# Expert products in plain fp32 with row numbers two chunks ahead, in a two-block transformer kernel

**Trace summary.** One profiled execution on the slowest core, in us unless ns is written; L12 is line 12 of the kernel. 1 busy time (PEld: TensorE's weight loads), 2 busy tenths in 40 slices (PEclk: granted clock), 3 DMA queues, 4 the chain that ended last, 5 costly groups with the idle time before them and its releaser, 6 DMA issues.

```text
span 2819.4 us, 32379 instructions
## 1 busy us (share of the span) xinstructions
PE 2615.2 (93%) x12030; PEld 2142.5 (76%) x12030; DVE 1486.1 (53%) x2352; ACT 1085.5 (39%) x1762; POOL 131.7 (5%) x151
## 2 busy tenths in 40 slices
PE   7999989999999999999999999999999995877885
PEld 5777877888877778888888787788867884666664
DVE  5445554444464466634444636566544454766765
ACT  5445333222244543432222333433333223655653
POOL 1000000000000000000000000200000010111111
PEclk9999999999999999999999899999999997989987
DMA  5212443323222123342322212121122242878784
GB/s 171 83 60 68 161 142 98 101 90 103 90 89 76 60 68 98 119 141 92 101 90 93 75 60 96 55 75 60 46 64 98 79 149 112 290 281 296 282 287 165
DMA packets 154359, 335.74 MB, mean 119 GB/s; under 512 B 12562, under 2 KB 59794, under 8 KB 153616
## 3 DMA queue, kind: packets, MB, share of 16 engines
q1 hardware_dynamic: 142496, 287.62, 30.6%
q0 software_dynamic: 9456, 38.33, 4.1%
q10 hardware_dynamic: 2304, 8.39, 0.7%
HBM read 318.51 MB, written 23.10 MB: 121 GB/s over the span
## 4 chain that ended last, share of the span: by engine, by line
PE 72%; issue 15%; DVE 6%; ACT 4%; DMA 2%; POOLq 1%; POOL 0%; SPq 0%; ACTq 0%; DVEq 0%
PE bank L816 21%; PE bank L818 20%; PE bank L817 20%; PE bank L1154 2%; DVE wlo L1932 2%; ACT whi L1419 2%; PE bank L1181 2%; PE bank L974 1%; POOLq L690 1%; PE bank L998 1%; DMA raw<-in_w_out 1%; PE bank L838 1%; PE bank L1168 1%; DMA x<-in_x 1%; ACT p L1712 1%
## 5 line engine op out<-in xcount | busy, mean ns | idle before, releaser
L1932 DVE TENSOR_TENSOR wlo<-raw,whi 128x2048 fp32r<-128x2048 f32 (+2 forms) x177 | 399.3, 2258 | 546.2 <-ACT whi L1419 545.7
L816 PE MATMUL bank<-whi,nThi 128*128 128x512 f32 (+1 forms) x1408 | 586.8, 417 | 10.2 <-DVE wlo L1932 9.6
L1419 ACT ACTIVATE whi<-raw 128x2048 fp32r<-128x2048 f32 (+2 forms) x177 | 333.6, 1888 | 608.5 <-PE bank L818 583.8
L818 PE MATMUL bank<-whi,nTlo 128*128 128x512 f32 (+1 forms) x1408 | 557.2, 396 | 0.0
L817 PE MATMUL bank<-wlo,nThi 128*128 128x512 f32 (+1 forms) x1408 | 555.9, 395 | 0.0
L816 PEld LDWEIGHTS bank<-whi,nThi 128*128 128x128 f32 x1408 | 280.1, 199 | 81.9 <-issue 23.9
L816 PE MATMUL bank<-nThi,whi 128*128 128x512 f32 x864 | 341.5, 395 | 0.7 <-DVE nTlo L1960 0.7
L818 PE MATMUL bank<-nThi,wlo 128*128 128x512 f32 x864 | 338.1, 391 | 0.0
L817 PE MATMUL bank<-nTlo,whi 128*128 128x512 f32 x864 | 337.9, 391 | 0.0
L818 PEld LDWEIGHTS bank<-whi,nTlo 128*128 128x128 f32 x1408 | 279.4, 198 | 56.6
L817 PEld LDWEIGHTS bank<-wlo,nThi 128*128 128x128 f32 x1408 | 281.0, 200 | 46.0
(11 more groups left out here) (413 smaller groups left out, 3815.0 us busy)
## 6 DMA issues: line engine op xcount, KB each, us to landing
raw<-in_w_in SPq DMA_DIRECT2D x144, 512.0 KB, 4.6
rawx<-in_w SPq DMA_DIRECT2D x96, 512.0 KB, 4.9
raw<-in_w SPq DMA_DIRECT2D x96, 512.0 KB, 7.6
raw<-in_w_ffn_in SPq DMA_DIRECT2D x88, 512.0 KB, 4.5
raw<-in_w_ffn_out SPq DMA_DIRECT2D x44, 512.0 KB, 4.0
raw<-in_w_out SPq DMA_DIRECT2D x24, 512.0 KB, 4.8
raw<-in_w_gate SPq DMA_DIRECT2D x24, 512.0 KB, 4.3
y_rows<-ysb ACTq DMA_DIRECT2D x16, 512.0 KB, 3.3
```

The source lines that it names most:

```text
L816: nc.tensor.matmul(o, lh, rh, start=first, stop=False)
L818: return nc.tensor.matmul(o, ll, rh, start=False, stop=last)
L1419: return nc.scalar.activation(whi[:, s, 0:width], raw[:, s, 0:width], ACT.Copy)
L1932: return v.tensor_tensor(wlo[:, s, 0:width], raw[:, s, 0:width], whi[:, s, 0:width].bitcast(F32), ALU.subtract)
```

**Starting point.**

| What | Value |
|---|---|
| Time, median of 3 runs | 2818.22 us (2817.06 to 2818.96) |
| The profiled execution's own time | 2821.26 us |
| Its span in the profile | 2819.4 us |
| TensorE busy | 2615.2 us (93%) |
| VectorE busy | 1486.1 us (53%) |
| ScalarE busy | 1085.5 us (39%) |
| Granted TensorE clock, mean | 0.961 |
| DMA, mean over the span | 119 GB/s |
| Splits of expert weights, ScalarE and VectorE | 6 each per chunk, 1.9 and 2.3 us each |

**Computes.**

```python
def hier_moe(xn, w_group, b_group, w_sub, b_sub, w1, w3, w2):
    ...
    top_p, top_e = lax.top_k(sp, MOE_TOPK)          # MOE_TOPK = 2
    ...
    for e in range(N_EXPERTS):                      # 16 experts
        hid = jax.nn.silu(t @ w1[e]) * (t @ w3[e])  # [512,1024] @ [1024,512], twice
        out = out + combine[:, e:e + 1] * (hid @ w2[e]).astype(jnp.float32)  # [512,512] @ [512,1024]
    return out.astype(xn.dtype).reshape(b, s, d)

h = h + hier_moe(rmsnorm_2(h, g_ffn[l]), ...)
return rmsnorm_2(h, g_final)
```

**Patch.** The experts' weights are no longer split: TensorE waits for the landing of each unit and multiplies plain fp32 by plain fp32, one matmul where there were three. The upper and lower parts of the gathered rows and of the hidden values become one plain copy each, halves of the former on ScalarE and VectorE. SyncE reloads a buffer when TensorE has read it. One-hots and row numbers are made two chunks ahead, and the gather of chunk i+2 begins within chunk i, once the rows of chunk i+1 are transposed. GpSimd no longer runs a small tensor operation and a drain ahead of each gather. The SyncE block stands behind that of TensorE in the file, as it takes counts from it.

```diff
# TensorE
+            def landed(i, j):
+                if j < 3:
+                    pe.wait_ge(raw_full[(U + j) % RING], 32 * ((U + j) // RING + 1) + 32 * i)
+                else:
+                    pe.wait_ge(s_rawx[j - 3], 32 * (i + 1))
+                return raw_of(U, j)
...
-                hi, lo = parts(U, j)
-                pe.wait_ge(split_done, U + j + 1 if isinstance(i, int) else U + 6 * i + j - 1)
+                w = landed(i, j)
                 for kk in range(4):
                     k = 4 * (j % 2) + kk
-                    last = product(bank[b][:, :], xghi[:, k, :], xglo[:, k, :], hi[:, kk * 512:kk * 512 + 512],
-                                   lo[:, kk * 512:kk * 512 + 512], k == 0, k == KT - 1)
+                    last = nc.tensor.matmul(bank[b][:, :], xt[:, k, :], w[:, kk * 512:kk * 512 + 512],
+                                            start=k == 0, stop=k == KT - 1)
...
-                            last = product(bank[b][:, :], hthi[:, f, :], htlo[:, f, :], hi[:, w0:w0 + 512],
-                                           lo[:, w0:w0 + 512], f == 0, f == 3)
+                            last = nc.tensor.matmul(bank[b][:, :], ht[:, f, :], w[:, w0:w0 + 512], start=f == 0, stop=f == 3)
...
             def chunk(i, more_follow=True):
                 into(i, 0)
                 if more_follow:
-                    slot_ids(i + 1)
+                    slot_ids(i + 2)
# SyncE
+            def first_units(i):
+                e = expert_of(i + 1)
+                first = isinstance(i, int)
+                for j in range(4):
+                    if j % 2:
+                        sp.wait_ge(bank_full[j // 2], uses[j // 2] + i + 1)
+                    else:
+                        sp.wait_ge(first_half, F + j // 2 + (1 if first else 3 * i))
+                    expert_unit(j, e)
+            def last_units(i):
+                e = expert_of(i)
+                sp.wait_ge(first_half, F + 3 * i + 2)
+                expert_unit(4, e)
+                sp.wait_ge(bank_full[7], uses[7] + i)
+                expert_unit(5, e)
# GpSimd
             def gather(i):
                 pool.wait_ge(gid_done, i + 1)
-                pool.tensor_tensor(ahead[:, 0:1], ones[:, 0:1], ones[:, 0:1], ALU.mult)
-                pool.drain()
+                pool.sem_inc(gathers_begun, 1)
                 gather_rows()
...
+            gather(1)
             with pool.Fori(0, last) as i:
-                gather(i + 1)
+                gather(i + 2)
# ScalarE
+            def rows_turned(i):
+                full(2, i + 1)
+                nc.scalar.activation(xt[:, 0:4, :].rearrange("p k n -> p (k n)"), bank[2][:, :], ACT.Copy)\
+                    .then_inc(bank_free[2], 1)
...
             def chunk(i, more_follow=True):
-                if not first:
-                    split_expert(i - 1, 5)
-                if more_follow:
-                    split_expert(i + 1, 0, (first_half, F + (1 if first else 3 * i)))
-                    split_expert(i + 1, 1, (bank_full[0], u[0] + i + 1))
                 full(0, i + 1)
                 nc.scalar.activation(msg[:, :], bank[0][:, :], ACT.Silu).then_inc(bank_free[0], 1)
                 if more_follow:
-                    split_expert(i + 1, 2, (first_half, F + (2 if first else 3 * i + 1)))
-                    rows_hi(i + 1)
-                    split_expert(i + 1, 3, (bank_full[1], u[1] + i + 1))
-                split_expert(i, 4, None if first else (first_half, F + 3 * i + 2))
+                    rows_turned(i + 1)
# VectorE
             def chunk(i, more_follow=True):
                 if more_follow:
-                    one_hots(i + 1)
-                    row_numbers(i + 1)
-                if not first:
-                    split_expert(i - 1, 5)
-                if more_follow:
-                    for j in range(3):
-                        split_expert(i + 1, j)
+                    one_hots(i + 2)
                 done(0, i + 1)
                 full(1, i + 1)
                 v.tensor_tensor(mh[:, :], bank[1][:, :], msg[:, :], ALU.mult).then_inc(bank_free[1], 1)
                 if more_follow:
-                    rows_lo(i + 1, 0)
-                    rows_lo(i + 1, 1)
-                    split_expert(i + 1, 3)
-                split_expert(i, 4, not more_follow)
...
+                    rows_turned(i + 1)
+                    row_numbers(i + 2)
+                full(4, i + 1)
+                v.tensor_copy(ht[:, :, :].rearrange("p k n -> p (k n)"), bank[4][:, :]).then_inc(bank_free[4], 1)
```

More of the change, by code:

```diff
@@ L257, in build @@
         ymlo = at(46, "ymlo", [P, 4, SEQ], F32R)
-        xghi = at(0, "xghi", [P, KT, P], F32R)
-        xglo = at(4, "xglo", [P, KT, P], F32R)
+        xt = at(4, "xt", [P, KT, P])
         mh = at(8, "mh", [P, HID2])
         msg = at(10, "msg", [P, HID2])
-        hthi = at(12, "hthi", [P, 4, P], F32R)
-        htlo = at(14, "htlo", [P, 4, P], F32R)
+        ht = at(12, "ht", [P, 4, P])
         ysb = at(16, "ysb", [P, D])
@@ L297, in build @@
         rowid = at(39.9375, "rowid", [P, TOK])
-        ahead = at(39.96875, "ahead", [P, 1])
+        squares = at(0, "squares", [P, D])
         xg = at(40, "xg", [P, D])
@@ L301, in build @@
         rawx = [at(46 + 8 * n, f"rawx{n}", [P, UNIT]) for n in range(3)]
-        more = at(70, "more", [P, 2, UNIT], F32R)
         def raw_of(U, j):
             return raw[:, (U + j) % RING, :] if j < 3 else rawx[j - 3][:, :]
[L308 to L315, removed]
         sb("arena", [P, 86 * 256])
@@ L395, in build @@
         hot_done = sem("hot_done")
-        ht_hi = sem("ht_hi_done")
         s_y = sem("expert_rows_stored")
@@ L405, in build @@
         gid_done = sem("row_numbers_done")
+        gathers_begun = sem("gathers_begun")
         class Ledger:
@@ L703, in _ @@
             last = pool.value_load(ids[0:1, CHUNKS:CHUNKS + 1], min_val=SEQ * 2 // P - 1, max_val=CHUNKS - 2)
+            gather(1)
             with pool.Fori(0, last) as i:
-                gather(i + 1)
+                gather(i + 2)
+            pool.wait_ge(s_xg, 16 * last + 48)
+            pool.sem_inc(gathers_begun, 1)
             pool.wait_ge(s_y, 16 * last + 32)
-            pool.tensor_tensor(ahead[:, 0:1], ones[:, 0:1], ones[:, 0:1], ALU.mult)
-            pool.drain()
+            pool.sem_inc(gathers_begun, 1)
             for t in range(TOK):
@@ L1324, in _ @@
             place["uses", "moe"] = list(c.uses)
+            place["halves", "moe"] = c.halves
             u, U = list(c.uses), c.unit
@@ L1370, in turn_hidden, with outof @@
                 last.then_inc(bank_full[4], 1)
-            def outof(i, final=False):
+            def outof(i):
                 free(4, i + 1)
                 for j in range(2):
-                    hi, lo = parts(U, 4 + j)
-                    pe.wait_ge(split_done, U + 6 * i + j + (5 if final else 9))
+                    w = landed(i, 4 + j)
                     for half in range(2):
@@ L1404, in _ @@
             turn_rows(0)
+            slot_ids(1)
             chunk(0)
@@ L1410, in _, with load, unit, group_in @@
             chunk(last_chunk, False)
-            outof(last_chunk, True)
+            outof(last_chunk)
+        @block.sync
+        def _(sp):
+            c = Ledger()
+            def load(s, parts):
+                for off, src, k, width in parts:
+                    dst = raw[:, s, off:off + k * width].rearrange("p (k n) -> p k n", k=k)
+                    sp.dma_start(dst, src).then_inc(raw_full[s], 16)
+            def unit(parts):
+                if c.unit >= RING:
+                    sp.wait_ge(split_done, c.unit - RING + 1)
+                load(c.unit % RING, parts)
+                c.unit += 1
+            def group_in(s0, base, w_gate, w_up):
+                for half in range(2):
+                    s = (s0 + half) % RING
+                    if base is not None:
+                        sp.wait_ge(split_done, base + half)
+                    for j, w in enumerate((w_gate, w_up)):
+                        src = w.rearrange("(k p) n -> p k n", p=P)[:, 4 * half:4 * half + 4, :]
+                        dst = raw[:, s, :].rearrange("p (k n) -> p k n", k=4)[:, :, 256 * j:256 * j + 256]
+                        sp.dma_start(dst, src).then_inc(raw_full[s], 16)
+            def group_out(s, base, w_down):
+                sp.wait_ge(split_done, base)
+                src = w_down.rearrange("(k p) n -> p k n", p=P)
+                for k in (1, 0):
+                    sp.dma_start(raw[:, s, k * D:k * D + D], src[:, k, :]).then_inc(raw_full[s], 16)
+            for l in range(LAYERS):
+                for n, parts in enumerate(units_before_groups(l)):
+                    for t in {(0, 0): (0,), (0, 1): (1, 2, 3)}.get((l, n), ()):
+                        sp.dma_start(x[:, t, :], A["x"][0, t * P:t * P + P, :]).then_inc(s_x[t], 16)
+                    unit(parts)
+                if l == LAYERS - 1:
+                    for half in range(2):
```

(144 more changed lines are left out.)

**Outcome.** Change in run time: -1.6%.

The changed kernel takes 2773.61 us (median of 4 runs, 2772.22 to 2776.06), beside it the kernel before 2818.59 us; the ratio is 0.984, 95% interval 0.9823 to 0.9857. That is 45 us less. The profiled execution took 2773.21 us, with a span of 2771.4 us, 48.0 us shorter than that of before.

The account below looks back on a forecast made before the run. TensorE was taken to set the expert stage's chunk period, with idle gather waits in it. 36 us over 15 periods, 2 to 3 us at the first chunk, less 1.4 us at the last: 37 us, 2781 us, range 2764 to 2803.

Parts of the forecast that it names:

- The price of the products: Expert stage, each chunk: 72 split products (16.4 us) become 24 plain fp32 ones (20.6 us), 4.2 us more.
- The wait goes because the gather gets almost a whole chunk to land: Expert stage, each chunk: TensorE's 4.8 us wait for gathered rows, with 0.4 us on the weight loads, is removed.
- The slow stretch behind the wait: Expert stage, after each gather wait: TensorE's slow-clock stretch goes, about 1.5 us a chunk; granted clock was 0.90.
- 15 periods of 2.4 us, 36 us: Expert stage: the chunk period falls from 25.25 to about 22.8 us, 2.4 us less, 36 us over 15 periods.
- The start: First chunk of the expert stage: no longer waits for splits, 2 to 3 us gained.
- The end: Last chunk of the expert stage: its second products take 1.4 us longer.
- DMA as the next limit: Weight loads in the expert stage: must rise from 290 to 320 GB/s, share 0.80 to 0.88; should fit.
- weights that land late as there is no second copy: Expert stage: one unit a chunk lands 3.4 us late, period 26.2 us, 2832 us in all; slower had chance 0.07.

**Why the prediction held, and which of its steps did not.**

**Outcome.** The kernel became 45 us faster (ratio 0.984) where 37 us were forecast, 2781 us against 2773.61, inside the range of 2764 to 2803. The main cause of the gain is that the gather of the routed rows no longer keeps TensorE waiting: TensorE's idle time ahead of the transposes of gathered rows fell from 78.6 us (17.4 us once, at the start, and 4.4 us on average in each of 14 chunks) to 5.3 us, and the slow stretch of the clock behind each wait went with it. The plain fp32 products, the headline of the change, cost time: with everything but them the kernel took 2718.89 us (ratio 0.9641), 55 us less than with them.

Which part of the change ended the wait depends on where it was. At the start it was the removal of a one-column GpSimd tensor operation and a drain ahead of the gather: with both put back into the changed kernel the time rose by 8.1 us, all of it there. Inside the chunks more than one part was enough. Taken out of the old kernel alone, operation and drain gave 63 us (2756.45 us, ratio 0.9774); but with both kept, plain products and the longer lead together still left no wait (22.41 us a chunk; 2781.72 us, 38 us below the old kernel's 2819.64 us in that comparison).

**The price of the products: right.** Forecast were 24 plain products at 0.86 us in place of 72 split ones at 0.228 us, 4.2 us more a chunk. Measured were 0.86 us each; the last chunk, which has no gather, went from 16.84 to 21.08 us, 4.2 us more; and the other chunks took 22.41 us against 18.61 us with the split products under the same order of work, 3.80 us. The Trainium skill ("FP8 and Floating Point Precision", section TensorE Precision Notes) says that true fp32 makes four passes through the array. 0.86 us is 3.8 times 0.228 us, close to that. Three split products take 0.684 us, so in this kernel, where TensorE is the limit and the splits fit beside it, they beat one plain product.

**The wait goes because the gather gets almost a whole chunk to land: enough, but not needed.** With plain fp32, no operation and drain, and the old lead of one chunk, the time is the same, 2773.63 us. The runs show three things that shorten the wait. First, the small GpSimd operation took 2.2 us instead of 0.2 us, because it ran beside VectorE's splits, and 0.84 us passed between it and the gather; with operation and drain gone from the old kernel the wait fell from mostly 3.5 to 5.5 us to 0.5 to 3 us. Second, plain products help twice under the same lead: TensorE came for the rows 9.2 us after the gather began and not 7.3 us, as it had longer work first, and the gather landed in a median of 6.6 us and not 9.3 us, with the splits gone. Third, the longer lead took away what was left beside split products, and brought another 38 us there (2756.45 to 2718.89 us). The forecast named only the third. Plain products with operation, drain and the old lead all kept were not run. An estimate from these rows says that TensorE wouldn't wait then either: operation and drain cost a gather about 1 us without the splits beside them, which leaves 8.2 of the 9.2 us, and it needs 6.6.

**The slow stretch behind the wait: right.** Forecast was that 1.5 us a chunk come back. The granted clock went from 0.90 to 1.00 in the stage, and eight transposes behind the wait from 1.97 us to 1.05 us. From the start of the transposes to that of the fifth product behind them it was 3.45 us in a chunk of the old kernel, and 1.81 us with the same split products and no wait: 1.6 us. Wait and slow stretch together were put at 6.7 us a chunk. With the split products kept and both gone, a chunk went from 25.16 to 18.61 us, 6.6 us.

**15 periods of 2.4 us, 36 us: the total right by luck, its parts not.** From the hidden values of the first chunk to those of the last 36.2 us were gained. But 14 chunks gained 2.9 us each, among other things as a chunk's transposes, row numbers and gaps were 1.8 us and not 2.1, and the 15th, which has no gather to wait for, lost 4.2 us. The two errors cancel.

**The start: the mis-sized term.** The forecast gave the first chunk 2 to 3 us, for splits that it no longer waits for. It became 2.4 us longer instead (20.15 to 22.53 us, from its first transposes to those of its hidden values). Some waiting did go: TensorE had waited 1.46 and 2.39 us for VectorE there, and after it waited 1.45 us. But the forecast left out that the first chunk's own 16 products are dearer too, by 16 x (0.86 - 0.684) = 2.8 us, and that the longer lead puts the second chunk's row numbers ahead of them. With plain products and the old lead this stretch took 20.34 us.

And 15.1 us came ahead of it, where nothing was forecast. The first drain held the first gather back: 8.90 us passed between the tensor operation and the gather. Putting operation and drain back into the new kernel brought 8.1 us of time and the same 8.90 us in the trace; with the drain alone in the old kernel the gather was still 9.2 us behind its row numbers. Some 3 us more belong to the landing of that gather (7.5 us before, 4.2 us after): held back, it ran into the loads of the second expert's weights, which began at 2372.25 us, ahead of the gather at 2378.54. With operation and drain put back into the new kernel, the gather was as late, at 2375.49 us, but those loads began only at 2390.45 us, and it landed in 4.9 us. That fits, though no run changed the loads alone. The last 3 us are the row numbers' own time, 2368.75 us before and 2365.80 after; as it lay between 2365.7 and 2370.0 us over all the profiles, whatever the kernel, it is not put down to the change. The 17.44 us of idle time ahead of the first transposes stood in the trace of the kernel before.

**The end: about right.** 1.4 us were forecast lost, 0.9 us were.

**DMA as the next limit: wrong as a limit.** 320 GB/s at a share of 0.88 were forecast, 324 to 329 GB/s at 0.94 came. But with split products the same transfers ran at 398 GB/s at a share of 1.02, and TensorE was still busy throughout. The danger named in the forecast, weights that land late as there is no second copy, showed only once: the last unit of the last expert, 1.86 us.

**What to carry to other kernels.**

When a change bundles arithmetic, order and housekeeping, price each alone: here, added in this order, the housekeeping (tensor operation and drain gone) gave 63 us, the order (the longer lead) 38 us more, and the arithmetic took 55 us back, so the bundle was a gain that hid a loss. Such prices hold for one order of adding only, when several parts remove the same wait: added last, the same housekeeping was worth 8 us. Before a wait is hidden with a longer lead or with longer work, look at what the engine that feeds it does between its trigger and its issue; in each chunk of the old kernel a one-column operation and a drain took 3.1 us there, and 9.5 us the first time. And a stage's first pass deserves its own line in the sum: an idle time of 17 us that happens once is worth as much as 1 us in each of 16 chunks.

**What the runs showed of the hardware.**

- The first drain of GpSimd ahead of a gather held the next instruction back by 8.90 us behind the tensor operation (0.58 us), with VectorE's splits beside it or without them, and with no tensor operation ahead the gather still came 9.2 us after its row numbers, where it is 1.0 us without a drain; from the end of a later tensor operation to the gather, with a drain between, it was 0.83 to 0.98 us, and a later drain with no operation ahead cost about 0.1 us. What it waits for that first time is open.
- GpSimd's operation of one column took 2.24 us beside VectorE's split and 0.19 us without it. In the kernel before:

```profile
2414.25 2.29 DVE L2600 TENSOR_TENSOR more<-rawx,more 128x2048 fp32r<-128x2048 f32 x1
2414.36 2.24 POOL L689 TENSOR_TENSOR ahead<-ones 128x1 f32<-128x1 f32 x1 [17.26 <-DVE gid L2726]
```

  It begins 0.11 us after the split and ends 0.06 us after it. The Trainium skill ("SBUF — State Buffer", section Who interferes with whom) says that a VectorE instruction with two SBUF inputs contends with a GpSimd instruction that reads SBUF; the rows agree: the split reads `rawx` and `more`, the operation reads `ones`, and it waited the split out.
- The gather's own instruction on GpSimd also takes 2.1 to 2.3 us beside the splits and 0.94 us without them, so more than the operation suffers there. It too ran out the split that it met and ended about 0.8 us behind it: with the drain kept and the operation gone, a gather ran from 2416.31 to 2418.45 us and a split from 2415.35 to 2417.64 us.
- A DMA share of 0.94 at 329 GB/s was no sign of a limit near: 398 GB/s came at a share of 1.02. The Trainium skill ("HBM Reference", section Specifications (TRN2)) puts a core that streams alone at about 425 GB/s; the rate here stays below it.
